# One pair of split-weight buffers exchanged for one more slot of the weight ring

## The edit

The ring has seven slots instead of six, and there are three pairs of split buffers instead of four. Each takes 8 KB of a partition. With `NB` also changes how far ahead pieces are split, and after how many loads of the next stage the SyncE program looks at whether tokens overflowed.

```diff
-NRING = 6
+NRING = 7
 SPARE_AT = 8384
 RW = 2048
-NB = 4
+NB = 3
 PC = 1024
```

## What the kernel has to compute

```python
def first_block(x, ...):
    for layer in range(2):
        mix = conv_mixers(...) if layer % 2 == 0 else stick_breaking_attention(...)
        x = layer_norm(ALPHA * x + mix, ...)
        ffn = hierarchical_moe(x, ...)      # 32 experts, top 2 of one group
        x = layer_norm(ALPHA * x + ffn, ...)
    return x

def second_block(x, ...):
    h = x
    for i in range(2):
        xn = _rms(h, norm_mix[i])
        h = h + (_mixer_ab(xn, ...) if i % 2 == 0 else _mixer_nsa(xn, ...))
        h = h + _swiglu(_rms(h, norm_ffn[i]), ...)
        gate = sigmoid(_rms(h, norm_ple[i]) @ w_ple_gate[i])
        h = h + gate * (p[i] @ w_ple_proj[i])
    return h

# expert e of the mixture: w_up[e] is 1024 x 1024, w_down[e] is 512 x 1024
gate, up = split(xc @ w_up[e], 2); y = (silu(gate) * up) @ w_down[e]
```

## Baseline

| what | before |
|---|---|
| median of 3 runs | 2172.13 us (2170.82 to 2174.88) |
| profiled execution, its time | 2170.39 us |
| its span in the trace | 2168.6 us |
| TensorE matmul busy | 1707.3 us (79%) |
| VectorE busy | 811.3 us (37%) |
| ScalarE busy | 638.3 us (29%) |
| granted TensorE clock, mean | 0.885 |
| chain that ended last | PE 45%, DMA 38%, DVE 9%, ACT 5% |

### Its profile

One profiled execution on the slowest core, in us unless ns is written; L12 is line 12 of the kernel. 1 busy time (PEld: TensorE's weight loads), 2 busy tenths in 40 slices (PEclk: granted clock), 3 DMA queues, 4 the chain that ended last, 5 costly groups with the idle time before them and its releaser, 6 DMA issues.

```text
span 2168.6 us, 34957 instructions
## 1 busy us (share of the span) xinstructions
PE 1707.3 (79%) x14842; PEld 1206.9 (56%) x14842; DVE 811.3 (37%) x1636; ACT 638.3 (29%) x1183; POOL 36.0 (2%) x62
## 2 busy tenths in 40 slices
PE   7967766777667876777677764988999788789997
PEld 7944333333337754333333332858998677479995
DVE  5853111111115444211111114675555555845554
ACT  4331000000013441100000002464444444644443
POOL 0000000000000000000000000010000100100000
PEclk9878889888987897887888897989999887989999
DMA  7246999999994323999999996544555542235550
GB/s 275 96 165 277 418 419 419 419 419 419 419 418 182 114 97 141 418 419 418 419 418 419 419 418 270 211 106 159 182 194 175 140 156 86 40 127 194 181 188 25
DMA packets 85123, 568.04 MB, mean 262 GB/s; under 512 B 9675, under 2 KB 14027, under 8 KB 18363
## 3 DMA queue, kind: packets, MB, share of 16 engines
q1 hardware_dynamic: 79888, 549.63, 64.2%
q0 software_dynamic: 4400, 14.55, 2.7%
q10 hardware_dynamic: 668, 1.49, 0.2%
HBM read 564.54 MB, written 1.10 MB: 261 GB/s over the span
## 4 chain that ended last, share of the span: by engine, by line
PE 45%; DMA 38%; DVE 9%; ACT 5%; issue 2%; POOL 0%; ACTq 0%; SPq 0%; DVEq 0%; POOLq 0%
DMA ring<-in_expert_w_up 14%; DMA ring<-in_expert_w_down 13%; PE ps L408 11%; DMA arena<-in_expert_w_down 6%; PE ps L429 6%; PE ps L430 6%; PE ps L431 6%; PE ps L452 5%; PE ps L906 4%; DMA arena<-in_expert_w_up 3%; PE ps L474 1%; DVE arena L1613 1%; DMA ring<-in_odd_w_qk 1%; DMA ring<-in_w_in_ab 1%; PE ps L890 1%
## 5 line engine op out<-in xcount | busy, mean ns | idle before, releaser
L363 DVE TENSOR_TENSOR wlo<-ring,whi 128x1024 fp32r<-128x1024 f32 x272 | 330.9, 1225 | 331.6 <-ACT whi L357 331.3
L906 PE MATMUL ps<-ring,arena 128*32 128x256 f32 x4096 | 303.1, 422 | 165.3 <-DMA ring<-in_expert_w_up 100.6
L357 ACT ACTIVATE whi<-ring 128x1024 fp32r<-128x1024 f32 x272 | 286.4, 1058 | 380.8 <-PE ps L431 203.4
L429 PE MATMUL ps<-XHL,wlo 128*128 128x256 f32 x1024 | 295.1, 288 | 22.4 <-DVE arena L1957 8.0
L906 PEld LDWEIGHTS ps<-ring,arena 128*32 128x32 f32 x4096 | 125.0, 118 | 316.1 <-DMA ring<-in_expert_w_up 142.1
L430 PE MATMUL ps<-XHL,whi 128*128 128x256 f32 x1024 | 293.2, 286 | 0.0
L431 PE MATMUL ps<-XHL,whi 128*128 128x256 f32 x1024 | 293.0, 286 | 0.0
L1260 DVE COPY arena<-ps 128x256 f32<-128x256 f32 x64 | 27.2, 424 | 512.1 <-PE ps L906 512.1
L429 PEld LDWEIGHTS ps<-XHL,wlo 128*128 128x128 f32 x1024 | 200.3, 196 | 25.5 <-issue 14.4
L430 PEld LDWEIGHTS ps<-XHL,whi 128*128 128x128 f32 x1024 | 200.3, 196 | 0.8
L431 PEld LDWEIGHTS ps<-XHL,whi 128*128 128x128 f32 x1024 | 200.0, 195 | 0.0
(11 more groups left out here) (317 smaller groups left out, 1963.1 us busy)
## 6 DMA issues: line engine op xcount, KB each, us to landing
ring<-in_expert_w_up SPq DMA_DIRECT2D x192, 1024.0 KB, 20.6
ring<-in_expert_w_down SPq DMA_DIRECT2D x64, 1024.0 KB, 21.3
arena<-in_expert_w_up SPq DMA_DIRECT2D x44, 1024.0 KB, 20.5
arena<-in_expert_w_down SPq DMA_DIRECT2D x42, 1024.0 KB, 21.3
R<-in_expert_w_down SPq DMA_DIRECT2D x22, 1024.0 KB, 21.0
ring<-in_w_ffn_gate SPq DMA_DIRECT2D x22, 1024.0 KB, 4.8
ring<-in_w_ffn_up SPq DMA_DIRECT2D x22, 1024.0 KB, 4.8
ring<-in_w_ffn_down SPq DMA_DIRECT2D x22, 1024.0 KB, 4.9
```

The lines of the kernel that those rows point to most:

```text
L357: act.activation(hi, src, ACT.Copy).then_inc(*w_hi.up(k))
L363: dve.tensor_tensor(lo, src, hi.bitcast(F32), ALU.subtract).then_inc(*w_lo.up(k))
L429: pe.matmul(o, wl[:, c, cs_], XH[:, x, :], start=(x == 0), stop=False)
L906: m = pe.matmul(dst[WIN * j:WIN * j + WIN, :], x, w[:, 256 * j:256 * j + 256], start=first, stop=last)
```

## On the chip

Change in run time: +0.53%.

The changed kernel took 2184.39 us (median of 6, 2179.47 to 2192.66) where the kernel before took 2171.48 us in the same rounds (2167.62 to 2174.88): 1.0053 times the time before, 95% interval 1.0035 to 1.0072. By this ratio it is slower by some 11.5 us (the two medians lie 12.9 us apart), and outside the range that was forecast.

What follows compares the result with a forecast made beforehand. The prediction took the expert stages as bound by loads, with DMA at 419 GB/s; -5.0 us for the slot, +2.3 and +1 us for stalls gave -1.7 us, so 2170.4 us, range 2164.5 to 2175.5.

Steps and rivals of the forecast that it cites:

- the list of places where a lead of two pieces shows: Where VectorE works long between splits: convolution taps, 2.3 us, and attention of block two, about 1 us; none in SwiGLU.
- the sum: Whole kernel: -5.0 us from the slot, +2.3 at the convolution, +1 in block two's attention, giving -1.7 us.
- the attention of block two: TensorE finishes two pieces at 1380.1, the third is split by 1380.3; three such places cost about 1 us together.
- Piece 18 of the convolution: During the convolution's taps TensorE wants this piece at 87.6 and gets it at 89.9, a 2.3 us stall.
- SwiGLU: In these networks a split takes 2.4 us against two pieces of 2.8 us each, so no stall.
- The strongest way to the other side: SwiGLU networks: TensorE stalls 0.5 us in each of 22 rounds, ending near 2180 us; slower by over 0.2% got 0.13.
- The gain of the slot: Both expert stages: one more load enters during DMA's idle time, so each ends 2.5 us earlier, 5.0 us together.

## Review

### Why the prediction was wrong

The prediction was 2170.4 us, a gain of 1.7 us; the change costs about 11.5 us (1.0053 times the time before, 1.0035 to 1.0072; 1.0048 when measured again).

**The main cause is the loss of the fourth pair of split buffers: pieces are split two ahead in place of three, and no pair is to spare. The largest loss that the traces show is in the convolution mixer and its output product.** With three pairs and the ring left at six slots the kernel took 1.0078 and 1.0043 times the time before, in two measurements. In the profiled executions, 9.0 of 13.8 us are lost by the end of the convolution's output product. It ended at 149.5 to 153.0 us in four executions with three pairs, and at 143.2 and 140.3 us in two with four pairs and three pieces ahead. With one single split of the changed kernel put ahead of the chain of waits there, three pairs and seven slots kept, it ended at 145.5 us, and the kernel took 1.0028 times the time before in place of 1.0053 and 1.0048 (4.3 to 5.4 us; the intervals overlap).

**The step that failed is the list of places where a lead of two pieces shows.** In the sum the third pair cost 3.3 us, at two places: 2.3 at the taps of the convolution and 1 in the attention of block two. The output product and the gates cost nothing in it. The prediction looked for stalls inside a running series of products: how long VectorE works between two splits, against two pieces of TensorE's work. It left out a place where TensorE waits for other reasons and uses the pieces in store meanwhile. The convolution's output product begins as soon as its first half is there; the splits that come next stand behind the normalisation and the activation of the other half, in program order. Before, three of eight pieces were multiplied in that wait; now it is two, so 65 matmuls in place of 53 stand between its end and the first residual sum, and they took 16.68 us in place of 12.32. Of those 4.4 us, 2.7 is the piece (12 matmuls at 0.23 us) and the rest a lower clock behind the longer wait: single groups of four matmuls took 1.91 us where 1.09 us was usual, and the granted clock between 132 and 142 us was 0.83, against 1.00 in the kernel before. The two gates have the same fault in small: their third piece is split only when the stage's own input has come, 0.8 us of waiting and 1.1 us of stage each. The list did not have them either.

**The stalls that were forecast are there, in their sizes.** Piece 18 of the convolution: 2.3 us forecast, 2.5 measured, in all profiled executions with a lead of two. What it costs up to the products that follow it depends on the clock. Where the granted clock was 0.60 to 0.79 between 87 and 95 us (four executions, the two of the changed kernel among them) these came at 96.7 to 97.8 us; where it was 1.00 (four others, two of them with three pairs), at 94.7 to 95.2; with three pieces ahead and four pairs, at 92.0 and 93.2. The attention of block two: about 1 us forecast, three idle times of 0.3 us measured, 0.8 together; with three pairs and six slots the stage was 0.9 and 1.1 us longer. The changed kernel lost 4.7 and 2.4 us there, part of it by the clock. SwiGLU: no stall forecast, none measured; the two networks took 197.4 and 197.3 us before and after. (With three pairs and six slots the first took 199.1 us in both executions, without a new wait, at a granted clock of 0.83 in place of 0.94 over its first 30 us.) The strongest way to the other side, a loss in every round of them, did not happen; the kernel became slower in another way.

**The gain of the slot was right in size and half lost behind.** DMA was idle ahead of the expert stages and one load more went in: in two executions of the changed kernel the next-to-last expert's last load was used 2.6 and 2.2 us, then 2.0 and 2.5 us sooner after the start of the stage, against 2.5 forecast. With five slots in place of six it was 2.4 and 2.9 us later, and that kernel took 1.0021 times the time before. But the stage does not end with the load. Turning, scattering and the last two products follow, and where TensorE's clock was low there, the stage as a whole gained only 0.4 us, or lost 0.3; in the other cases it gained 1.2 and 2.6. The sum took the landing of a load for the end of the stage; of the 5.0 us that it counted for the two stages, 1.6 and 2.3 were measured.

**Lead and buffers are two things, and this took a run to see.** At the moment when a split is made, the kernel before waits for the same piece of TensorE as the changed one: three ahead with four pairs, two ahead with three. In a run with four pairs, the splits made only two ahead, that wait goes to a piece that is done earlier. That kernel took 1.0018 and 1.0004 times the time before, although its convolution lost 7.8 and 7.6 us just the same; with each split made to wait for the piece three back, as three pairs force it to, 1.0054 (1.0035 to 1.0074). So a shorter lead costs half a per cent only where the pairs are scarce too: with a pair to spare, most of what the convolution loses is made up elsewhere, some 3 us of it in the SwiGLU networks, in the first of which TensorE's waits fell by 1.7 us; the rest is not placed. Of the half per cent that the wait costs the traces show 4.1 and 0.9 us in the two SwiGLU networks, the first of them partly the clock, 1.3 us in the attention of block two, and 0.6 to 0.9 us at the end of the convolution's output product. How the rest divides between waits and the clock stays open.

**Part of each profiled difference is the clock, not the change.** The start of the attention of block two cost 2.9 us in the first profiled execution of the changed kernel, at a granted clock of 0.68; the next execution of the same kernel had 1.00 there, and TensorE had been idle ahead of it in the same way in both (15.0 and 14.8 us, then 1.6 and 1.8). The Trainium skill, TensorE: Matmul & The Clock Gate, Part 1, says that the number of slow matmuls at the start of a kernel varies from run to run of one kernel. The traces agree, in the middle of a kernel too: 29 against 43 matmuls in nearly equal stretches. The stick-breaking attention took 168.9 us in two executions, at a granted clock of 0.66 over 40 us, where eight others took 162 to 164 us, the kernel before among them at 0.91. So a difference between two single executions of this kernel can hold 3 to 6 us of this kind in one stage, and the whole has to be judged by the ratios.

### What to carry to other kernels

Where an engine prepares work ahead, look for the consumer's long waits as well as for its steady rate: what is in store when a long wait begins is what gets done in it, and each unit less in store is a unit more behind it. If storage has to be given up, see whether a preparation can move ahead of the chain in program order first; one split moved here ended the output product 6.6 us sooner, about 5 of it behind the moved split. In this kernel a slot more of the ring ahead of a saturated stage gained one load per stage, at the last loads, and only what the tail left of it at the end.

### What the runs showed that was not expected

The same stall can cost different amounts: the 2.5 us of idle time at piece 18 stood in eight executions, and in four of them the granted clock was 0.60 to 0.79 between 87 and 95 us in place of 1.00, so that the next products came 1.5 to 3.1 us later than in the other four. What decided between the two is not shown. And the end of an expert stage varied from execution to execution as much as the slot was worth: from the use of expert 30's last load to the last scatter it took 14.7 and 14.1 us before, and 17.0 and 15.1, then 14.2 and 16.8 us in the changed kernel.
